# Layer two of a two-layer backbone: the gate row multiplied into the down weights, and H added in the matmul accumulation

### What does this kernel compute?

```python
for l in range(DEPTH):
    ...
    u2 = h * (1 + sc2) + sh2
    ...
        f_lat = grouped_moe(u2.reshape(B * S, D), w_router, b_router, moe_w_gu[l], moe_w_dn[l]).reshape(B, S, D)
    h = layer_norm(alpha * h + g2 * f_lat, ln2_g[l], ln2_b[l])

def grouped_moe(t, w_router, b_router, w_gu, w_dn):
    ...
    for e in range(N_EXPERTS):
        g_, u_ = jnp.split(t @ w_gu[e], 2, axis=-1)
        out = out + gates[:, e:e + 1] * ((jax.nn.silu(g_) * u_) @ w_dn[e]).astype(jnp.float32)
    return out.astype(t.dtype)
```

### What was edited?

In layer two the down pairs of experts 1 to 15 are multiplied by the gate row as VectorE moves them from staging to the ring (a tensor_tensor in place of a tensor_copy). Those of expert 0 are multiplied in place in the ring before the copies of expert 1 start. H is added to the token sums by eight matmuls with the identity at block 28, behind the down projection there. In the last round (b = 31) the addition of block 29's rows stands behind the down projection of block 30 and no longer ahead of it. The statistics of the last norm and its subtraction read the token sums in PSUM, in quarters of 256 columns; the multiplication by the gate row and the addition to H behind the last block are gone.

```diff
--- before.py
+++ after.py
@@ -248,6 +248,9 @@
         parts = N_STAGED if l < layer else n + 1
         fills += sum(stage_of(l, x) == name for x in range(parts))
     return fills
+
+
+RESIDUAL_AT = blocks(DEPTH - 1) - 3
 
 
 def quad_halves(layer, b):
@@ -684,6 +687,7 @@
         w_loaded = [sem(f"expert_pair_loaded{x}") for x in range(NP)]
         w_staged = {name: sem(f"staged_in_{name}") for name in staging}
         border_loaded = {x: sem(f"border_modulation_loaded_{name}") for x, name in BORDER.items()}
+        unscaled_loaded = [sem(f"first_expert_down_pair_loaded{x}") for x in range(KD // 2, NP)]
         constants_reloaded = sem("constants_reloaded")
         partners_loaded = sem("partners_loaded")
         w_used = [sem(f"expert_pair_used{x}") for x in range(NP)]
@@ -1013,7 +1017,8 @@
                 for x in range(NP):
                     n = index[("expert", l, x)]
                     sp.wait_ge(stream[n - NS][1], stream[n - NS][2])
-                    load_pair(ring[:, n % NS, :], x, pairs[x][0]).then_inc(w_loaded[x], 16)
+                    landed = unscaled_loaded[x - KD // 2] if l and x >= KD // 2 else w_loaded[x]
+                    load_pair(ring[:, n % NS, :], x, pairs[x][0]).then_inc(landed, 16)
                 for n in range(STAGES_EARLY[l] + STAGES_FIRST[l], N_STAGED):
                     stage(l, n)
 
@@ -1795,6 +1800,13 @@
                             if t == nt - 1:
                                 last.then_inc(block_added, 1)
 
+                def add_residual():
+
+                    pe.wait_ge(rows_used, 2 * l + 2)
+                    for t in range(nt):
+                        for q in range(QUAD):
+                            mm(token_bank(t, q), ident[:, :], H[:, t, q * 2 * P:(q + 1) * 2 * P], False, False)
+
                 wait_routing(pe, l, COUNTED)
                 loads = None
                 for b in range(nb + 1):
@@ -1817,12 +1829,16 @@
                         up(b, (4, 5), loads)
                         for p, i in quad_halves(l, b):
                             quad_transposes(p, i)
-                    if l and b >= 2:
+                    if l and 2 <= b < nb:
                         add_to_tokens(b - 2)
                     if b < nb:
                         up(b, (6, 7), loads)
                     if b:
                         down(b - 1, loads_before)
+                    if l and b == RESIDUAL_AT:
+                        add_residual()
+                    if l and b == nb:
+                        add_to_tokens(b - 2)
 
                 pe.wait_ge(down_drained, base + nb)
                 if l == 0:
@@ -2796,7 +2812,20 @@
                 if l:
                     for t in range(nt):
                         gain_and_bias(2 * l + 1, t)
+                def gated_weights(dst, src):
+
+                    row = g2_last.unsqueeze(1).broadcast_to([P, 2, D])
+                    return v.tensor_tensor(dst.rearrange("p (x n) -> p x n", x=2), src.rearrange("p (x n) -> p x n", x=2),
+                                           row, ALU.mult)
+
                 wait_routing(dve, l, COUNTED)
+                if l:
+                    for half in range(2):
+                        wait_drained(dve, "g2", l, half)
+                    for x in range(KD // 2, NP):
+                        dve.wait_ge(unscaled_loaded[x - KD // 2], 16)
+                        w = ring[:, index[("expert", l, x)] % NS, :]
+                        gated_weights(w, w).then_inc(w_loaded[x], 16)
                 for e in range(1, NE):
                     before_e = dve.value_load(blocks_to[0:1, e - 1:e], min_val=1, max_val=n_blocks[l])
                     for x in range(NP):
@@ -2804,23 +2833,15 @@
                         dve.wait_ge(w_staged[stage_of(l, pair)], 16 * stage_fills(l, pair))
                         dve.wait_ge(w_used[x], before_e + blk_base[l])
                         n = index[("expert", l, x)]
-                        v.tensor_copy(ring[:, n % NS, :], staging[stage_of(l, pair)]).then_inc(w_loaded[x], 16)
+                        dst, src = ring[:, n % NS, :], staging[stage_of(l, pair)]
+                        last = gated_weights(dst, src) if l and x >= KD // 2 else v.tensor_copy(dst, src)
+                        last.then_inc(w_loaded[x], 16)
                     if l == 0 and 0 <= e - FIRST_GAIN < nt:
                         gain_and_bias(2 * l + 1, e - FIRST_GAIN)
 
 
                 def add_experts(t):
                     y = y_tok[t][:, 0:D]
-                    if l:
-                        dve.wait_ge(block_added, QUAD * n_blocks[l])
-                        for half in range(2):
-                            wait_drained(dve, "g2", l, half)
-                        for q in range(QUAD):
-                            cols = slice(q * 2 * P, (q + 1) * 2 * P)
-                            last = v.tensor_tensor(y[:, cols], token_bank(t, q), g2_last[:, cols], ALU.mult)
-                        link(last)
-                        link(v.tensor_tensor(H[:, t, :], H[:, t, :], y, ALU.add))
-                        return
                     dve.wait_ge(gathered[t], 16 * (l + 1))
                     link(v.tensor_tensor(y, y, y_tok[t][:, D:2 * D], ALU.add))
                     for c in range(2):
@@ -2837,13 +2858,21 @@
                             add_experts(t)
                         norm_half(2 * l + 2, h)
 
+            dve.wait_ge(block_added, QUAD * n_blocks[DEPTH - 1])
             for t in range(2):
-                add_experts(t)
-                statistics(t).then_inc(ln_var, 1)
+                sums = st[:, 2 * t:2 * t + 2, :].rearrange("p a b -> p (a b)")
+                for q in range(QUAD):
+                    last = v.bn_stats(sums[:, 6 * q:6 * q + 6], token_bank(t, q))
+                link(last)
+                v.bn_aggr(mv[:, t, :], sums).then_inc(ln_var, 1)
             dve.wait_ge(ln_loaded, 32 * (2 * DEPTH + 1))
             for t in range(2):
                 dve.wait_ge(ln_var, norm_steps(2 * DEPTH) + t + 1)
-                link(v.scalar_tensor_tensor(H[:, t, :], H[:, t, :], mv[:, t, 0:1], ln_g, ALU.subtract, ALU.mult))
+                for q in range(QUAD):
+                    cols = slice(q * 2 * P, (q + 1) * 2 * P)
+                    last = v.scalar_tensor_tensor(H[:, t, cols], token_bank(t, q), mv[:, t, 0:1], ln_g[:, cols],
+                                                  ALU.subtract, ALU.mult)
+                link(last)
                 dve.wait_ge(ln_std, norm_steps(2 * DEPTH) + t + 1)
                 link(v.reciprocal(rstd[:, t:t + 1], sd[:, t:t + 1]))
                 v.scalar_tensor_tensor(H[:, t, :], H[:, t, :], rstd[:, t:t + 1], ln_b, ALU.mult, ALU.add).then_inc(h_ready, 1)
```

### Where does the old version spend its time?

The page is one execution under the profiler, slowest core; times in us unless marked ns, Lnnn a source line. Parts: engine busy times, 40 slices in busy tenths (PEclk is TensorE's granted clock), DMA queues, the critical chain, the costliest instruction groups (busy, mean ns, idle before and its releaser), DMA issues.

```text
span 1621.4 us, 31699 instructions
## 1 busy us (share of the span) xinstructions
PE 1524.3 (94%) x13308; PEld 976.7 (60%) x13308; DVE 871.3 (54%) x1554; ACT 371.5 (23%) x894; POOL 275.5 (17%) x303
## 2 busy tenths in 40 slices
PE   6999999899999999899999896999999998999985
PEld 3454576564444468666666455757688887566642
DVE  3159946576777743642436437494552126554455
ACT  1100048541000010422222122003651002212211
POOL 0300000101112300143434320000000000543321
PEclk9999999999999999999999997999999999999997
DMA  9633220105857962899769999443125467999993
GB/s 341 176 104 94 78 68 27 52 27 183 276 151 243 327 221 70 315 373 378 274 263 399 413 367 303 135 120 104 43 58 190 147 221 287 386 415 415 415 415 137
DMA packets 147391, 365.23 MB, mean 225 GB/s; under 512 B 11201, under 2 KB 90665, under 8 KB 130355
## 3 DMA queue, kind: packets, MB, share of 16 engines
q1 hardware_dynamic: 125472, 296.86, 49.6%
q0 software_dynamic: 19328, 60.62, 11.1%
q10 hardware_dynamic: 2451, 5.73, 1.2%
HBM read 356.66 MB, written 10.62 MB: 227 GB/s over the span
## 4 chain that ended last, share of the span: by engine, by line
PE 68%; DVE 5%; DMA 3%; ACT 2%; SPq 1%; issue 1%; POOL 1%; ACTq 0%; DVEq 0%; POOLq 0%
PE psum L1193 66%; DMA yab<-in_moe_w_gu 1%; DMA uT<-in_moe_w_gu 1%; SPq L942 1%; PE psum L1735 1%; PE psum L1482 0%; POOL qkT_mqk L1102 0%; DVE st L2233 0%; DVE ring L2807 0%; DVE H L2829 0%; DVE st L2234 0%; DVE H L2246 0%; ACT uT L1905 0%; POOL convT L1086 0%; DMA ys<-qkT_mqk,y_row 0%
## 5 line engine op out<-in xcount | busy, mean ns | idle before, releaser
L1193 PE MATMUL psum<-uT,ring 128*128 128x512 f32 (+1 forms) x1440 | 491.8, 499 | 5.3 <-ACT uT L1905 2.1
L1193 PEld LDWEIGHTS psum<-uT,ring 128*128 128x128 f32 x1440 | 272.2, 191 | 213.2 <-issue 193.0
L1193 PE MATMUL psum<-ring,mo_tok 128*32 128x256 f32 x4992 | 311.3, 384 | 16.7 <-DVE ring L2807 16.5
L1193 PEld LDWEIGHTS psum<-ring,mo_tok 128*32 128x32 f32 x4992 | 157.1, 111 | 120.8 <-DVE ring L2807 23.5
L1193 PE MATMUL psum<-ring,v_tok 128*32 128x256 f32 x2496 | 149.1, 379 | 0.5 <-ACT v_tok L2154 0.5
L2386 DVE SCALAR_TENSOR_TENSOR convT<-upad_extra,cwT,convT 128x512 f32<-128x512 f32 (+1 forms) x240 | 132.4, 614 | 2.1
L1193 PEld LDWEIGHTS psum<-ring,v_tok 128*32 128x32 f32 x2496 | 81.4, 110 | 53.8 <-ACT v_tok L2154 0.8
L1193 PE MATMUL psum<-ring,uT 128*128 128x256 f32 (+1 forms) x576 | 113.1, 357 | 0.0
L1193 PEld LDWEIGHTS psum<-ring,uT 128*128 128x128 f32 x576 | 99.5, 191 | 15.3 <-issue 4.2
L1193 PE MATMUL psum<-yab,ring 128*128 128x512 f32 (+1 forms) x256 | 85.2, 486 | 0.0
L1193 PE MATMUL psum<-qkT_mqk 32*128 32x256 f32 (+5 forms) x752 | 81.4, 411 | 2.8 <-DVE qkT_mqk L2769 0.9
(11 more groups left out here) (372 smaller groups left out, 1644.5 us busy)
## 6 DMA issues: line engine op xcount, KB each, us to landing
ring<-in_w_in SPq DMA_DIRECT2D x104, 512.0 KB, 4.9
uT<-in_moe_w_gu SPq DMA_DIRECT2D x22, 1024.0 KB, 19.5
yab<-in_moe_w_gu SPq DMA_DIRECT2D x21, 1024.0 KB, 18.5
arena<-in_moe_w_gu SPq DMA_DIRECT2D x21, 1024.0 KB, 18.3
mv_tok<-in_w_mod POOLq DMA_DIRECT2D x32, 512.0 KB, 4.9
convT<-in_w_mod POOLq DMA_DIRECT2D x32, 512.0 KB, 5.6
qkT_mqk<-in_moe_w_gu SPq DMA_DIRECT2D x14, 1024.0 KB, 18.5
ring<-in_w_mod SPq DMA_DIRECT2D x24, 512.0 KB, 10.6
```

What stands on the lines that cost most here:

```text
L1193: return nc.tensor.matmul(dst, lhsT, rhs, start=start, stop=stop)
```

### What were the times without the change?

| | us |
|---|---|
| median of 3 runs | 1628.25 |
| lowest, highest | 1624.89, 1634.49 |
| time of the profiled execution | 1623.16 |
| span of its profile | 1621.4 |
| TensorE (PE) busy | 1524.3 (94%) |
| VectorE (DVE) busy | 871.3 (54%) |
| ScalarE (ACT) busy | 371.5 (23%) |
| GpSimd (POOL) busy | 275.5 (17%) |

### What was predicted before the run?

It took TensorE, never idle from 1400 to 1560 us, to set the end around the change. 7.2 + 2 + 2 - 4.5 - 0.3 = 6.4 us more gave 1634.5 us, likely between 1629 and 1641.

### What happened to the run time?

Run time went up by 0.71%.

| | before | after |
|---|---|---|
| median, us | 1626.41 (13 runs) | 1638.27 (13 runs) |
| lowest, highest | 1623.82, 1634.49 | 1635.27, 1642.69 |
| profiled execution, us | 1623.16 | 1640.9 |
| VectorE busy, us | 871.3 | 904.5 |
| GpSimd busy, us | 275.5 | 294.4 |

The ratio is 1.0071, 95% interval [1.006, 1.0082]: the change makes the kernel slower by about 12 us. The profiled executions lie further apart (17.7 us) than the medians (11.9 us).

The account below looks back on a forecast made before the run.

Parts of the forecast that it names:

- within 0.5%: Whole kernel: the outcome that its time changes by no more than 0.5% either way; chance 0.62.
- A multiplying copy costs 1.2 us more.: VectorE's down-pair copies: 2.4 us estimated for a multiplying copy of 2048 values per partition, against 1.23 us for a plain one.
- Three longer waits where an expert has one block, 7.2 us, and 2 us of a slower TensorE behind them.: TensorE's three 2.85 us waits each hold two multiplying copies, 7.2 us more; slow matmuls may spread, 2 us, uncertain.
- The H matmuls cost nothing.: At the third wait: the eight H matmuls fall into it and add no time.
- 2 us at the start, as the copy of a pair that TensorE needs comes late.: Expert 0's two in-place multiplications, 4.8 us, make the first copy end near 1388 instead of 1384: about 2 us more.
- The end saves 4.5 us, the later addition 0.3 us.: Kernel end: 8.3 us become about 3.4, PSUM reads add some 0.4: 4.5 us less; later addition perhaps 0.3 less.
- All other changes of expert hide the longer copies, since TensorE is never idle there.: Expert changes other than from one-block experts: two or more blocks hide the longer copies, so no time was added.
- strongest rival: Longer waits each halve TensorE's speed for a whole block: 4 us more, 1639 us; slower by over 0.5% had 0.34.

### Why was the prediction right in its direction and short by nearly half?

The multiplication in VectorE's copies is the main cause of the loss: with it left out, and H on TensorE and the norm from PSUM kept, the kernel took 1620.34 us, against 1638.27 us for the changed kernel and about 1626 us for the one before. So the multiplication costs 17.9 us and the rest of the change saves about 6 us. The prediction said 1634.5 us, between 1629 and 1641 us, with "within 0.5%" as the likeliest case; the time lies in that range, but the ratio is 1.0071 with its interval above 0.5%. The sum forecast was 6.4 us more, the medians differ by 11.9 us; the time came out nearer than the sum because the sum was put on a median of three executions, 1628.25 us, which is 1.8 us above that of the 13. Point by point:

- **A multiplying copy costs 1.2 us more.** Held, nearly: 2.29 us against 1.23 us for 2048 values per partition, and 1.07 us more from start to start in a series (2.21 against 1.14).
- **Three longer waits where an expert has one block, 7.2 us, and 2 us of a slower TensorE behind them.** Held, 8.5 us instead of 9.2: the first two waits went from 2.85 to 4.99 us, and the third grew as much, filled in part by the H matmuls. 3 x 2.14 = 6.4 us, and the other 2.1 us are one more stretch of slow matmuls: two instead of one, each with 3.64 us where 2.21 us is the faster time, and slower transposes and matmuls just behind. With the gate row left out of those three experts alone, the last five blocks went from 53.1 to 44.8 us and the kernel took 1629.83 us.
- **The H matmuls cost nothing.** Held: 3.72 us, all inside the third wait.
- **2 us at the start, as the copy of a pair that TensorE needs comes late.** The number held (2.1 us), the path did not, so the agreement is luck in part. TensorE waited 1.4 us for expert 0's two multiplications themselves and 0.3 us for a copy behind them, but what it waited for last, before and after, was GpSimd's product of the hidden row. GpSimd's operation ahead of that product went from 5.16 to 6.30 us and the product from 0.44 to 1.41 us, which is the 2.1 us.
- **The end saves 4.5 us, the later addition 0.3 us.** Held: 4.5 and 0.6 us.
- **All other changes of expert hide the longer copies, since TensorE is never idle there.** This step failed. It looked at TensorE's own wait for weights, and there the slack was enough. It didn't look at the third engine. GpSimd's operation that builds the block's token matrix takes 1.22 us alone, but 3.10 or 2.42 us before when it falls into the burst of copies, and it ends just behind the burst. Behind it on GpSimd stands the product that TensorE transposes next, and this had 0.5 us of slack at the first kind of block and 1.2 us at the second. With the multiplication the operation took 4.69 and 4.10 us, 1.6 to 1.7 us more, which uses both slacks up: TensorE waited 7.0 us for the product in all instead of 0.9 us, and the 24 blocks there took 7.8 us more (nine of them grew). With the gate row left out of experts 1 to 11 alone these blocks fell from 173.6 to 166.1 us, the waits to 0.9 us, and the kernel took 1632.5 us. With only one of the two pairs multiplied there, the operation took 1.0 to 1.1 us more than before, the blocks with the larger slack were back at their time before, and the others kept 0.5 us of 1.1 us.

So the missing term, 7.8 us, explains why the two traces show 13.3 us and not the 6.4 us forecast; the other terms together came out 0.9 us below their forecast. (By the medians the loss is 11.9 us.) The sign of it was in the profile before: 1.8 us as the mean of an operation whose usual time is 1.22 us, with 5.16 us in its longest case, behind which TensorE already waited 0.44 us.

The prediction's strongest rival was that each longer wait drops TensorE to half speed for a whole block, which gave 1639 us. Its time is close to the measured one, its mechanism is not: the blocks at those waits took 8.5 us more, less than the 9.2 us that the sum had for them.

That GpSimd is held by VectorE, and not late for its own reasons, is read from the durations: 1.22 us without copies beside it, and with them an end 0.9 us (before) and 0.25 us (after) behind the last copy of the burst shown; and only VectorE's work differed between the kernels in which it took 3.10, 4.10 and 4.69 us at the same kind of block. The Trainium skill, page "SBUF — State Buffer", section "Who interferes with whom", says that a VectorE copy in a two-port mode takes the port pair that VectorE shares with GpSimd, and that whoever issues first keeps the pair for the whole instruction and blocks the other; it also says that a VectorE instruction with two inputs in SBUF contends with a GpSimd instruction that reads SBUF. The trace agrees, also for the multiplication with its two inputs: at the start the operation began at 1387.32 us, during the two multiplications (1386.40 to 1390.89 us), made no end there and took 6.30 us. In which mode the copies ran is not in the trace. No run here took the hold away while it left VectorE's work as it is; that wasn't tried.

The loads from HBM did not limit it: before, the DMA engines were busy throughout from 1395 to 1580 us, yet what each of the two partial removals gave back in the blocks (8.3 and 7.5 us in the traces) was not lost behind them; the medians fell by 8.4 and 5.8 us.

### What carries over to other kernels?

- An operation that moves from the end of a kernel into the copies of its loop adds its time to each copy: here 4.5 us saved at the end stood against 30 copies of 1.1 us more and two added multiplications of 2.2 us each. Count the places where the copy, or something held by it, is the last thing waited for, and what each adds there.
- When VectorE's burst grows, look at what GpSimd does beside it. A GpSimd operation whose mean is well above its minimum (1.81 against 1.22 us here) may be held by VectorE. What waits for the work behind it is then late by the time that the hold grows (1.6 to 1.7 us here, for two copies of 1.07 us more), less its slack.
- A wait that can't be removed is the place for extra matmuls: the eight H matmuls (3.72 us) were free inside one of 5.06 us.

### What was not expected of the hardware?

- GpSimd was held through a series of VectorE instructions issued back to back, not only by the one that it met: 4.69 us across four copies, ending 0.25 us behind the last. The hold need not last to the end of a series: at the start the operation ended at 1393.62 us, while the third of four copies ran.
- The slow stretches of TensorE don't follow the length of the wait alone. With the gate row left out altogether, two waits of 2.85 us left the granted clock at 1.00 from 1560 to 1600 us. With it left out of the one-block experts alone, waits of the same 2.85 us were followed by matmuls of 3.36 and 3.21 us, and the granted clock was 0.91 in the same 40 us. These are one profile of each kernel, and their VectorE work at these waits is the same; why the clock (2.4 GHz at 1.00, partly 1.2 GHz below) falls in one and not in the other stays open.
